# Two first units in step behind matmuls on zeros, own x as an input of its own, the key gather behind it, tail copies on VectorE

### What does this kernel compute?

```python
def trunk_layer(x, conv_prev, ssm_h0, attend, w_in, conv_w, conv_b, ...):
    proj = x @ w_in
    z, xbc, dt, q, k, v, gates = jnp.split(proj, IN_SPLITS, axis=-1)
    xbc, conv_state = causal_dwconv(xbc, conv_prev, conv_w, conv_b)   # conv_state: last 3 rows of the input
    xs, bm, cm = jnp.split(xbc, [D_INNER, D_INNER + SSM_GROUPS * D_STATE], axis=-1)
    dt = jax.nn.softplus(dt.astype(f32) + dt_bias.astype(f32))
    ...
    y, h_last = ssd_scan(xs_h, dt, a, bm..., cm..., ssm_h0)
    ...
    attn_out = attend(q, k, v, sb_logit_bias) @ w_attn_br
    ...

def gather_pages(cache, page_table):
    g = cache[page_table]
    return g.reshape(page_table.shape[0], page_table.shape[1] * PAGE_SIZE, SB_KV_HEADS, SB_HEAD_DIM)
```

### Which lines change?

Units 0 and 1 are computed in one loop over k, unit 1 two steps behind unit 0, with its own three PSUM banks; its weight tile is loaded and split after two pieces of x. Ahead of the loop TensorE does 12 matmuls on a tile of zeros. Own x comes from an input of its own, laid out as the buffer is, where it was cut out of x by rows of 532 bytes. GpSimd's key gather waits until own x has landed. VectorE, not GpSimd, copies the tails of the four B channels. The wait for the constants moves to the first transpose.

```diff
@@ -86,6 +86,8 @@
          + [U_SLOT + 2 * t + 1 for t in range(XT)])
 RING = 5
 SETS = 2
+LAG = 2
+WARM = 12
 MORE = (2 * KT * NT - (UPT + 2 * KT) * W) // (KT * 128)
 
 
@@ -107,6 +109,7 @@
         return nc.dram_tensor(name, shape, F32, kind="ExternalOutput").ap()
 
     x_in = din("x", [128, KT, NT])
+    xo_in = din("xown_in", [128, KT, CW])
     w_in = din("w", [N_UNIT - 1, 128, KT * 128])
     wdt_in = din("wdt", [128, KT, HEADS])
     cst_in = din("cst", [128, C_END])
@@ -321,8 +324,9 @@
 
             sp.dma_start(wdt, wdt_in).then_inc(s_w[0], 16)
             for k in range(KT):
+                if k == LAG:
+                    load(1)
                 sp.dma_start(xin[k], x_in[:, k, :]).then_inc(s_x[k], 16)
-            load(1)
             sp.dma_start(headp[:, :], headp_in).then_inc(s_par, 16)
             sp.dma_start(colp[:, :], colp_in).then_inc(s_par, 16)
             sp.dma_start(sbd[:, :], sbd_in).then_inc(s_par, 16)
@@ -331,7 +335,7 @@
             sp.dma_start(cst[:, :], cst_in).then_inc(s_cst, 16)
             for u in range(3, RING):
                 load(u)
-            sp.dma_start(xo[:, :, :], x_in[:, :, OWN0 - 4:OWN0 + W]).then_inc(s_xo, 16)
+            sp.dma_start(xo[:, :, :], xo_in).then_inc(s_xo, 16)
             for u in range(RING, N_UNIT):
                 load(u)
                 if u == U_SLOT + 2:
@@ -362,18 +366,13 @@
                 mm(out, w_hi, lo, start=False, stop=False)
                 return mm(out, w_lo, hi, start=False, stop=stop)
 
-            def all_tokens(u, b0, between=(), k_outer=False):
+            def all_tokens(u, b0, between=()):
 
                 i_split = SPLIT.index(u)
                 pe.wait_ge(s_wl, i_split + 1)
-                if k_outer:
-                    order = [(k, n) for k in range(KT) for n in range(3)]
-                else:
-                    order = [(k, n) for n in range(3) for k in range(KT)]
+                order = [(k, n) for n in range(3) for k in range(KT)]
                 for i, (k, n) in enumerate(order):
                     lo, hi = PIECES[n]
-                    if k_outer:
-                        pe.wait_ge(s_xl, k + 1)
                     op = passes(PS[:, b0 + n, 0:NPIECE], i_split % SETS, k, xh[:, k, lo:hi], xl[:, k, lo:hi], k == 0,
                                 k == KT - 1)
                     if i == len(order) - 1:
@@ -400,16 +399,36 @@
                 return op
 
 
-            all_tokens(U_DT, 0, k_outer=True)
-            pe.wait_ge(s_cst, 16)
+            def step_of_unit(u, b0, k):
+
+                for n, (lo, hi) in enumerate(PIECES):
+                    op = passes(PS[:, b0 + n, 0:NPIECE], SPLIT.index(u), k, xh[:, k, lo:hi], xl[:, k, lo:hi], k == 0,
+                                k == KT - 1)
+                if k == KT - 1:
+                    op.then_inc(s_unit, 1)
+
+
+            pe.wait_ge(s_init, 5)
+            for _ in range(WARM):
+                mm(PS[:, 7, 0:128], sqacc[:, 0:128], sqacc[:, 0:128], start=True, stop=True)
+            pe.wait_ge(s_wl, 1)
+            for k in range(KT + LAG):
+                if k < KT:
+                    pe.wait_ge(s_xl, k + 1)
+                    step_of_unit(U_DT, 0, k)
+                if k == LAG:
+                    pe.wait_ge(s_wl, 2)
+                if k >= LAG:
+                    step_of_unit(U_B, 3, k - LAG)
 
             def turn_b(j):
+                if j == 0:
+                    pe.wait_ge(s_cst, 16)
                 pe.wait_ge(s_silu, j + 1)
                 if j:
                     pe.wait_ge(s_btok, j)
                 turn_tokens(xs, 6).then_inc(s_btr, 1)
 
-            all_tokens(U_B, 3)
             pe.wait_ge(s_dt, 1)
             all_tokens(U_B + 1, 0)
             turn_b(0)
@@ -742,9 +761,9 @@
             act.wait_ge(s_init, 1)
             nc.scalar.copy(wh[:, 0, :, 0:HEADS], wdt).then_inc(s_wh, 1)
             for k in range(KT):
+                if k == LAG:
+                    split_w(U_B)
                 split_x(k)
-                if k == KT - 1:
-                    split_w(U_B)
             act.wait_ge(s_par, 48)
             fn(headp[:, 1:2], headp[:, 1:2], ACT.Exp).then_inc(s_dta, 1)
             act.wait_ge(s_convp, 16)
@@ -1011,6 +1030,8 @@
                     dve.wait_ge(s_btr, i)
                 elif i:
                     dve.wait_ge(s_xtr, i - GROUPS)
+                if i < GROUPS:
+                    copy(tail[:, ct, :], raw[:, SEQ:SEQ + NTAIL]).then_inc(s_tail, 1)
                 ts(xs[:, :], raw[:, 0:ACCLEN], convp[:, ct, 0:1], convp[:, ct, 4:5], ALU.mult, ALU.add).then_inc(s_conv, 1)
                 for k in range(1, 4):
                     dve.wait_ge(s_conv, 4 * i + k)
@@ -1340,14 +1361,12 @@
                                             in_offset=bass.IndirectOffsetOnAxis(ap=pidx[:, n:n + 1], axis=0)).then_inc(s, 16)
 
             pool.wait_ge(s_xl, KT)
+            pool.wait_ge(s_xo, 16)
             load_pages(cache_k, s_kpg)
 
             def keep_tail(i, ct):
                 pool.wait_ge(s_raw, i + 1)
                 copy(tail[:, ct, :], raw[:, SEQ:SEQ + NTAIL]).then_inc(s_tail, 1)
-
-            for j in range(GROUPS):
-                keep_tail(j, 16 + j)
 
             pool.wait_ge(s_dt, 11)
             pool.dma_start(cum_scr, dtu[:, 0:OWN]).then_inc(s_cumw, 16)
@@ -1527,6 +1546,7 @@
         x[SEQ] = f(x_sample)[c, 0]
         own = {
             "x": x.T.reshape(KT, 128, NT).transpose(1, 0, 2),
+            "xown_in": x[OWN0 - 4:OWN0 + W].T.reshape(KT, 128, CW).transpose(1, 0, 2),
             "cst": _constants(c),
             "convp": np.concatenate([conv, f(state_conv)[0, c]], axis=0).reshape(8, CT, 128).transpose(2, 1, 0),
             "pages": np.broadcast_to(f(page_table)[c], (128, PAGES)),
```

### What does the profiler show before the change?

The page is one execution under the profiler, slowest core; times in us unless marked ns, Lnnn a source line. Parts: engine busy times, 40 slices in busy tenths (PEclk is TensorE's granted clock), DMA queues, the critical chain, the costliest instruction groups (busy, mean ns, idle before and its releaser), DMA issues.

```text
span 725.4 us, 12747 instructions; the slowest of 8 cores (707.9 to 725.4 us)
## 1 busy us (share of the span) xinstructions
PE 689.1 (95%) x5278; PEld 648.4 (89%) x5278; DVE 357.6 (49%) x542; ACT 313.1 (43%) x518; POOL 205.7 (28%) x313
## 2 busy tenths in 40 slices
PE   3959999999999999999999999999999999999995
PEld 3949985897988999999999999999899999999995
DVE  4319732502577877777777787877102021000003
ACT  4226422511567676777777766666310012110002
POOL 0440000820323434434454544334300111220000
PEclk9979999999999999999999999999999999999999
DMA  9941190321622222211222222225999986999920
GB/s 244 235 140 59 31 254 11 107 67 33 168 70 77 77 77 77 62 36 60 75 78 77 78 77 77 77 77 153 321 335 300 296 265 206 295 293 293 296 74 30
DMA packets 36808, 102.57 MB, mean 141 GB/s; under 512 B 4720, under 2 KB 13328, under 8 KB 36752
## 3 DMA queue, kind: packets, MB, share of 16 engines
q1 hardware_dynamic: 27728, 92.30, 42.8%
q0 software_dynamic: 2112, 5.27, 2.3%
q10 hardware_dynamic: 6912, 4.20, 2.2%
HBM read 98.76 MB, written 2.99 MB: 140 GB/s over the span
## 4 chain that ended last, share of the span: by engine, by line
PE 81%; ACT 6%; DVE 5%; DMA 3%; issue 3%; SPq 1%; ACTq 0%; DVEq 0%
PE PS L637 27%; PE PS L361 12%; PE PS L362 11%; PE PS L363 11%; PE PS L393 5%; PE PS L399 4%; ACT work L704 3%; PE PS L569 3%; DMA cst_sb<-cst 2%; PE PS L555 2%; PE PS L538 2%; DVE work L1193 1%; DVE xs L1017 1%; PE PS L465 1%; DMA ring<-w 1%
## 5 line engine op out<-in xcount | busy, mean ns | idle before, releaser
L361 PE MATMUL PS<-xh,wh 128*128 128x342 f32 x600 | 203.5, 339 | 16.7 <-DVE xl L998 11.3
L362 PE MATMUL PS<-xl,wh 128*128 128x342 f32 x600 | 194.5, 324 | 3.3 <-issue 3.1
L363 PE MATMUL PS<-xh,wl 128*128 128x342 f32 x600 | 193.5, 323 | 2.2 <-issue 2.2
L361 PEld LDWEIGHTS PS<-xh,wh 128*128 128x128 f32 x600 | 114.8, 191 | 33.9 <-issue 32.9
L704 ACT ACTIVATE work<-work 128x1024 f32<-128x1024 f32 (+5 forms) x83 | 81.5, 990 | 134.4 <-DVE work L1303 109.6
L362 PEld LDWEIGHTS PS<-xl,wh 128*128 128x128 f32 x600 | 115.2, 192 | 5.2 <-issue 5.2
L363 PEld LDWEIGHTS PS<-xh,wl 128*128 128x128 f32 x600 | 114.9, 192 | 1.9 <-issue 1.7
L1017 DVE SCALAR_TENSOR_TENSOR xs<-raw,convp_sb,xs 128x1028 f32<-128x1028 f32 x60 | 83.1, 1385 | 2.1
L1322 DVE SCALAR_TENSOR_TENSOR work<-work,PS 128x129 f32<-128x129 f32 x8 | 2.3, 290 | 111.1 <-PE PS L637 111.1
L393 PE MATMUL PS<-xo,ring 128*128 128x129 f32 (+1 forms) x448 | 53.7, 275 | 0.0
L393 PEld LDWEIGHTS PS<-xo,ring 128*128 128x128 f32 x448 | 51.8, 191 | 0.5 <-issue 0.4
(11 more groups left out here) (195 smaller groups left out, 1103.4 us busy)
## 6 DMA issues: line engine op xcount, KB each, us to landing
ring<-w SPq DMA_DIRECT2D x92, 512.0 KB, 5.5
late<-w SPq DMA_DIRECT2D x72, 512.0 KB, 5.4
work<-x SPq DMA_DIRECT2D x4, 513.0 KB, 9.1
big<-x SPq DMA_DIRECT2D x4, 513.0 KB, 12.5
big<-cum_scr ACTq DMA_DIRECT2D x16, 128.0 KB, 3.3
kT_v<-h ACTq DMA_DIRECT2D x16, 64.0 KB, 3.0
hl<-hlast POOLq DMA_DIRECT2D x16, 64.0 KB, 4.1
hd<-kT_v ACTq DMA_DIRECT2D x16, 64.0 KB, 3.1
```

Of the source, the lines that this page charges most:

```text
L361: mm(out, w_hi, hi, start=start, stop=False)
L362: mm(out, w_hi, lo, start=False, stop=False)
L363: return mm(out, w_lo, hi, start=False, stop=stop)
```

### What were the times without the change?

| | before |
|---|---|
| median of 3 runs | 728.29 us (725.6 to 750.95) |
| the profiled execution | 727.32 us, span 725.4 us (core 3) |
| spans of cores 0 to 3 | 723.8, 720.9, 720.6, 725.4 us (median 722.3, clock 0.989) |
| spans of cores 4 to 7 | 707.9, 715.6, 710.8, 712.2 us (median 711.5, clock 0.997) |
| TensorE busy | 689.1 us, 95% |
| VectorE, ScalarE, GpSimd busy | 357.6, 313.1, 205.7 us |
| chain that ended last | TensorE 81%, ScalarE 6%, VectorE 5%, DMA 3%, issue 3% |

### What was predicted before the run?

TensorE, busy 95% of the span, was taken as the bound. Core 3 falls from 725.4 by 10 and 0.5 to 715 us, core 5 to 713; runs lie 2 to 3 us above span; forecast 714 us, range 708 to 728.

### Faster or slower?

Change in run time: -0.66%.

| | before | after |
|---|---|---|
| median of 26 runs each | 727.4 us | 722.77 us |
| ratio, 95% interval | | 0.9934 (0.9916 to 0.9953) |
| profiled execution, its time and span | 727.32, 725.4 us | 720.56, 718.6 us |
| spans of cores 0 to 3 | 723.8, 720.9, 720.6, 725.4 us | 709.6, 718.6, 712.6, 717.4 us |
| spans of cores 4 to 7 | 707.9, 715.6, 710.8, 712.2 us | 710.5, 707.0, 709.1, 711.5 us |

The account below looks back on a forecast made before the run.

Parts of the forecast that it names:

- Reading the stall as lost time: Core 3, 41 to 50 us: 53 missing matmuls are 8.1 us; dies 10.8 us apart; 10 us for die 0.
- The change takes the overlap away: Start of die 0: own x in 4-KB pieces, keys after it, end late instructions behind full DMA engines; 10 us.
- The rival that the prediction named: No gain: late fetch follows the gather, stall moves later, lasts as long or longer, 728 to 732 us; no separate chance.
- Zeros save 2.0 us: First matmuls on TensorE: 17 took 4.70 us, against 57 in 9.00 us later; zeros can save 2.0 us.
- Two units together pay on core 5: Core 5 idled 1.7 us between 25 and 33 us; it falls from 715.6 by 2.5 to 713 us.
- the earlier weights: Start: first B weights, 512 KB, put six pieces of x 1.6 us later, giving back most of the zeros' saving on core 3.
- The tail copies were taken as short ones: VectorE's four tail copies, 0.19 us each on GpSimd, keep the later gather from holding the B units back.

Follow-up runs that it names:

- the first experiments: Four kernels on one chip (after: no key gather, gather held back, no zeros; before: gather's part alone), beside before at 724.14 to 728.56 us.

### Why was the prediction wrong, and what it had right?

**The main cause.** The change was to end a stall on the four cores of one die, and it only moved and shortened it. The stall belongs to the indirect gather of the keys. With the gather left out the kernel took 712.8 and 713.9 us, where the kernel before had a median of 725.9 us beside it. With plain transfers of the same size in its place it took 711.5 to 713.5 us in four runs on another chip, against 725.0 us there. The whole change brought 722.8 us against 727.4 us. With the gather held back to 62 us, the stall went to 75 to 90 us and the kernel took 723.9 us, 0.9971 of the kernel before (0.9944 to 0.9998).

**Reading the stall as lost time: right.** In the kernel before TensorE issued 6 matmuls on core 3 between 41 and 50 us, 59 on core 5. The prediction took 10 us for it on the slower die. On the chip of the first experiments the two worst cores of the slow die, which set the time, lay 11 to 14 us above the other die (723.0 and 722.5 against 709.5 to 711.2 us); without the key gather the dies lie together. With the stall gone the time is within 3 us of the 714 us that was forecast. But the forecast's own sum does not reach 714: 715 us of span and 2 to 3 us for the runs are 717 to 718 us, and the rest was taken off without a term.

**"The change takes the overlap away", for 10 us: this step failed.** The prediction saw x, weights, own x and 2 MB of keys in flight together, read the stall as instructions arriving late behind a full set of DMA engines, and concluded that a gather behind own x would be harmless. Own x in one piece, the gather behind it and VectorE's tail copies, put into the kernel before without the rest, gave 0.9995 of its time (0.9969 to 1.0022): the term of 10 us measures nothing. The trace that the prediction was made from already spoke against a full set of DMA engines. On core 3 the stall begins near 39 us with the engines full, but it goes on after they have emptied:

```profile
core 3: us, PE busy (x) PEld busy (x) DVE busy (x) ACT busy (x) POOL busy (x), PEclk, DMA share, GB/s
39.00:41.00 2.00, 0.63 (x2) 0.19 (x1) 0.00 (x0) 0.00 (x0) 1.46 (x3) 1.00 0.90 318
...
47.00:50.00 3.00, 2.29 (x4) 0.86 (x3) 0.00 (x0) 0.00 (x0) 0.00 (x0) 0.50 0.00 0
```

With the gather held back, the DMA engines were busy for 0.36 to 0.38 of the time between 75 and 85 us and for 0.00 in the last 5 us, and ScalarE and VectorE stood idle for 19 us. What the engines waited for while they stood is not shown by any row. The 42 packets of one instruction queue hold 0.69 MB, 16 KB each. On core 1 of the kernel after one of them lands between 42 and 43 us and the next between 68 and 69 us, so none falls into the stall from 50 to 58 us or ends it. On core 3 of the kernel before they land between 31 and 32 and between 57 and 58 us, around the stall from 39 to 50 us. The Trainium skill, Runtime: NRT & Kernel Launch, Instruction fetch mechanics, has instructions fetched in blocks of 16 KiB (256 instructions) through a queue of the sequencer's own; the trace agrees with the size of the block. By the Trainium skill, DMA: Bandwidth & Descriptors, Queues, rings and completion order, a DMA engine takes turns between the queues that have work; no run here shows these turns.

**The rival that the prediction named is what happened, only smaller.** It said that the stall might follow the gather wherever it goes, and last as long or longer, for 728 to 732 us. It followed, but in the profiled execution it cost less: 7.2 us on core 1, 5.8 on core 3, 2.9 on core 2 and 0.6 on core 0, where the four cores had lost 10.5 us in the mean before. The prediction gave 0.53 to a time within 2%, and 722.8 us lies there and inside its range of 708 to 728 us; as the step that was to bring the gain failed, that is luck and no support for it. Why the stall shrank is open: the gather's part of the change alone did not do it (0.9995), the whole change did (0.9934, 0.9916 to 0.9953), and the change without the zeros lies between (0.9973, 0.9941 to 1.0006). So it came with the two units together or the zeros, and the runs do not tell which. By how much each of the cores stalls varies from run to run: core 0 of the kernel after ended between 706.9 and 721.3 us.

**Zeros save 2.0 us: wrong.** The 12 matmuls on zeros were to spare the first real ones the slow clock. They end at 7 to 8 us and the first real matmul starts at 10 to 12 us. On core 1 the granted clock is 0.50 between 11.3 and 16 us, the lower of its two levels, and 14 matmuls come in 4.70 us, where 17 had come on the same core before. They start 0.285 us apart, as they did without the zeros, and later ones 0.157 us apart. The Trainium skill, TensorE: Matmul & The Clock Gate, What's actually happening, says that the default state is throttled and that activity releases it; the trace agrees, as the clock is at its lower level when the real matmuls of core 1 start, 4.66 us after the last on zeros. On core 5, where the gap was 2.60 us, the first real matmuls start 0.16 us apart, and from 11.85 us on 0.285 us apart, at a granted clock of 0.50 between 12 and 15 us: what the zeros had raised fell again before it could pay. With the zeros the eight cores had 550 matmuls between 11.3 and 25 us, without them 556, and before 557.

**Two units together pay on core 5, which was taken from 715.6 to 713 us: the idle time went, the gain at the end did not come.** Of the 2.5 us, 1.7 were idle time and some 0.4 what the zeros and the earlier weights left; the rest had no term. Between 25 and 33 us all eight cores now have 53 matmuls, where they had 39 to 50. On the die without a stall ScalarE copies the fourth B unit out of PSUM 1.2 us earlier in the mean. But the medians of its cores moved only from between 709.5 and 711.2 us to between 709.4 and 710.2 us, that of core 5 from 710.3 to 710.1 us. The 715.6 us of core 5 in the one profile read was above its median.

**The tail copies were taken as short ones: right.** They take 0.15 to 0.20 us each on VectorE. What moving them is worth by itself was not measured.

### What carries over to other kernels?

When several engines go idle together and come back within a few tenths of a microsecond, with no transfer and no wait in the profile that explains it, look for what else was running on all affected cores and move or remove it before taking any fix into the sum; moving it by some 30 us told the cause from a coincidence here. Read the DMA share inside the stall first: a share near 0 there rules out crowding as what keeps it going. A gap between dies in the spans of the cores is a price tag for such a stall, but not evidence that a change will collect it. Work put on TensorE to raise its clock was lost here, as it ended 2.6 to 4.7 us before the real work; whether a burst that reaches up to it would pay was not tried.

### What did the runs show of the hardware?

- An indirect gather of 2 MB by GpSimd slowed or stopped TensorE, ScalarE, VectorE and SyncE of the same core, beginning 11 to 16 us into it and ending up to 6.4 us after its last issue (89.97 us against 83.55 us), in a stretch with a DMA share of 0.00 at its end. As many bytes in plain transfers, by SyncE or by GpSimd, did not (all eight cores at 706.6 to 710.5 us). What stopped the engines is not shown, nor whether it takes the indirect form, its slower pace or its addresses.
- It did so on the cores of one die only, cores 0 to 3 on the chip of the first experiments. On another chip the spans of the kernel before point to cores 4 to 7 (medians 716.5 to 723.0 us there against 709.2 to 710.9 us). By the medians the odd cores of the die were hit hardest: 723.0 and 722.5 against 717.9 and 717.8 us.
- The gather of the values, as indirect as that of the keys, cost core 1 next to nothing at 110 to 136 us in the kernel without the key gather (58, 61 and 73 matmuls in three stretches of 10 us at a full clock). So the indirect form alone is not enough. In the kernel with the key gather held back, the gather of the values came with a dip on core 1 (TensorE busy for 7.56 and 7.80 of 10 us between 130 and 150 us).
- A stall costs twice: after it the first matmuls start 0.285 us apart, not 0.157 us, until the clock is back (core 1 of the kernel after, 58.6 to 60.9 us, granted clock 0.50).
- The indirect gather of one page takes 1.22 us from issue to issue on GpSimd (core 3 of the kernel before), a plain transfer of the same 128 KB 0.54 us.
- The clock column of the profile can read 1.00 from the start of an execution up to its first change, while the matmuls come at the pace of the lower level: 17 in 4.70 us at "1.00" on core 1 of the kernel before, 0.285 us apart.
